# Matmuls of a constant tile in five waits of TensorE, in a kernel of three transformer blocks

**Trace summary.** The page is one execution under the profiler, slowest core; times in us unless marked ns, Lnnn a source line. Parts: engine busy times, 40 slices in busy tenths (PEclk is TensorE's granted clock), DMA queues, the critical chain, the costliest instruction groups (busy, mean ns, idle before and its releaser), DMA issues.

```text
span 1903.6 us, 27030 instructions
## 1 busy us (share of the span) xinstructions
PE 1829.9 (96%) x8975; PEld 1456.3 (77%) x8975; DVE 1333.0 (70%) x1885; ACT 973.8 (51%) x1550; POOL 190.6 (10%) x135
## 2 busy tenths in 40 slices
PE   6999999999999999999999999997998999999998
PEld 5775778888888875678888888886656678888887
DVE  6989677777655899767777655694666477777544
ACT  5569654444433468764444443674655554444322
POOL 0100120000133100120000033100012300000111
PEclk9999999999999999999999999997999999999999
DMA  6220233333234330133333233434000223332332
GB/s 172 68 77 1 67 93 95 99 99 93 77 98 117 84 81 12 34 94 95 99 99 94 76 100 97 107 85 132 1 1 2 88 71 94 99 99 84 86 98 75
DMA packets 285095, 154.46 MB, mean 81 GB/s; under 512 B 16949, under 2 KB 283095, under 8 KB 285015
## 3 DMA queue, kind: packets, MB, share of 16 engines
q1 hardware_dynamic: 284596, 153.26, 27.9%
q10 hardware_dynamic: 419, 0.17, 0.0%
HBM read 151.31 MB, written 2.10 MB: 81 GB/s over the span
## 4 chain that ended last, share of the span: by engine, by line
PE 78%; DVE 10%; issue 6%; ACT 5%; DMA 0%; DVEq 0%; SPq 0%; ACTq 0%
PE bank L534 24%; PE bank L536 23%; PE bank L535 23%; DVE cacc L1647 3%; PE bank L903 1%; DVE w_lo L1510 1%; PE bank L943 1%; DVE nmax L1714 1%; PE bank L922 1%; ACT w_hi L1099 1%; DVE pr L1959 1%; DVE nmax L1943 1%; PE bank L1018 0%; DMA x_in<-in_x 0%; PE bank L683 0%
## 5 line engine op out<-in xcount | busy, mean ns | idle before, releaser
L1099 ACT ACTIVATE w_hi<-raw 128x1024 fp32r<-128x1024 f32 (+1 forms) x337 | 336.2, 1004 | 511.9 <-PE bank L536 507.4
L1510 DVE TENSOR_TENSOR w_lo<-raw,w_hi 128x1024 fp32r<-128x1024 f32 (+1 forms) x337 | 404.0, 1204 | 256.2 <-ACT w_hi L1099 255.3
L534 PE MATMUL bank<-h_hi,w_hi 128*128 128x512 f32 x1448 | 569.6, 393 | 10.9 <-DVE w_lo L1510 10.7
L535 PE MATMUL bank<-h_lo,w_hi 128*128 128x512 f32 x1448 | 564.5, 390 | 0.0
L536 PE MATMUL bank<-h_hi,w_lo 128*128 128x512 f32 x1448 | 564.4, 390 | 0.0
L534 PEld LDWEIGHTS bank<-h_hi,w_hi 128*128 128x128 f32 x1448 | 272.5, 188 | 75.2 <-issue 11.9
L535 PEld LDWEIGHTS bank<-h_lo,w_hi 128*128 128x128 f32 x1448 | 272.3, 188 | 58.3 <-issue 2.2
L536 PEld LDWEIGHTS bank<-h_hi,w_lo 128*128 128x128 f32 x1448 | 272.4, 188 | 56.6
L534 PE MATMUL bank<-a_hi,w_hi 128*128 128x512 f32 x528 | 206.1, 390 | 0.0
L536 PE MATMUL bank<-a_hi,w_lo 128*128 128x512 f32 x528 | 205.5, 389 | 0.0
L535 PE MATMUL bank<-a_lo,w_hi 128*128 128x512 f32 x528 | 205.4, 389 | 0.0
(11 more groups left out here) (313 smaller groups left out, 2217.9 us busy)
## 6 DMA issues: line engine op xcount, KB each, us to landing
raw<-in_w_up SPq DMA_DIRECT2D x132, 512.0 KB, 3.7
raw<-in_w_in SPq DMA_DIRECT2D x39, 512.0 KB, 3.9
raw<-in_w_down SPq DMA_DIRECT2D x48, 384.0 KB, 3.1
raw<-in_w_down SPq DMA_DIRECT2D x48, 320.0 KB, 2.9
raw<-in_w_o SPq DMA_DIRECT2D x16, 512.0 KB, 3.4
raw<-in_cmp_w SPq DMA_DIRECT2D x8, 512.0 KB, 4.0
raw<-in_w_out SPq DMA_DIRECT2D x8, 512.0 KB, 4.3
raw<-in_w_uq SPq DMA_DIRECT2D x8, 288.0 KB, 2.9
```

The lines of the kernel that those rows point to most:

```text
L534: mm(o, wh, mh, start=start, stop=False)
L535: mm(o, wh, ml, start=False, stop=False)
L1099: last = A_(dst(w_hi), src(raw), ACT.Copy)
L1510: last = v.tensor_tensor(dst(w_lo), src(raw), dst(w_hi).bitcast(f32), ALU.subtract)
```

**Starting point.**

- Time, median of 3 runs: 1905.97 us (1904.02 to 1907.99)
- Profiled execution: own time, span: 1905.42 us, 1903.6 us
- TensorE busy: 1829.9 us (96%), 8975 matmuls
- VectorE, ScalarE busy: 1333.0 us (70%), 973.8 us (51%)
- Chain that ended last: PE 78%, DVE 10%, issue 6%, ACT 5%
- Granted TensorE clock, mean: 0.985
- TensorE's wait before the norm's second half: 4.12 us, ended by ScalarE

**Reference program.**

```python
for l in range(DEPTH):                     # two blocks
    h = _rmsnorm(x, g_mix[l])
    p = h @ w_in[l]                        # first weights
    ...
# hybrid layer
blocks = ...                               # 31 windows of 32 tokens, stride 16
flat = blocks.transpose(...).reshape(B, nc, H, CMP_LEN * D)
ckv = jax.nn.gelu(flat @ w1) @ w2          # compress, for k and for v
o_cmp, p_cmp = compressed_attention(qn, ckv[0], ckv[1], t)   # 31 keys, softmax
...                                        # selected, window and sliding attention
mixed = jnp.concatenate([o_nsa, o_swa], axis=-1) @ w_out
h = h + rms_norm(mixed, attn_post_norm)    # mixing's norm
hn = rms_norm(h, ffn_pre_norm)
u = causal_dwconv(hn @ w_up, conv_w, conv_b)
```

**Change tried.** A helper multiplies `ones_r`, a constant 128 x 128 tile of float32r ones, by itself into a bank that holds nothing needed at the time. It is called before the loop of the two blocks (66 times), behind seven of the eight slabs of the compressed hidden layer (20 times each), between the two transposes behind it (15), before the transposes of the compressed softmax (66), and in mixing's norm (56). Waits are added so that the bank is read out before it is overwritten.

```diff
+            def keep_clock(n, b):
+
+                for _ in range(n):
+                    mm(bank[b][:, 0:P], ones_r[:, :], ones_r[:, :], start=True, stop=True)
+
...
+            keep_clock(66, 7)
             with pe.Fori(0, DEPTH) as L:
...
                     last.then_inc(slab_used.sem, 1)
+                    if t == 0 or q < JS // 4 - 1:
+                        keep_clock(20, 3)
...
+            pe.wait_ge(rc_done.sem, len(T_ORDER))
+            pe.wait_ge(sw_done.sem, len(ROPED))
             cmp_hidden(0)
             cmp_hidden(1)
             pe.wait_ge(v2_done.sem, 2 * NT)
             pe.wait_ge(gate_exp.sem, NT)
             cmp_turn(0)
+            keep_clock(15, 6)
             cmp_turn(1)
...
                 if s == 1:
+                    keep_clock(66, 7)
                     for n in range(2 * NT):
                         cmp_turned(n)
...
             last.then_inc(stat_done.sem, 1)
+            pe.wait_ge(mix_done.sem, KD - 2)
+            keep_clock(56, 2)
             pe.wait_ge(rstd_done.sem, rstd_done.at(N, 5))
```

**Outcome.** The kernel now needs 0.80% more time.

The changed kernel takes 1919.29 us (median of 3 runs, 1918.91 to 1920.55) against 1905.97 us: ratio 1.0080, 95% interval 1.0066 to 1.0095. It is slower by 13.3 us; 1901.0 us was forecast.

What follows compares the result with a forecast made beforehand. TensorE was taken to bound the kernel at these five places only between waits, its clock falling to about half; terms -1.7, -3.5, -1.0, -0.8 and +2.0 sum to -5.0 us, giving 1901.0 us, range 1896 to 1910.

Steps and rivals of the forecast that it cites:

- The price of one filler: At all five places: a filler takes about 57 ns at full clock, so 66 take 3.8 us, 56 3.2, 20 1.1.
- strongest rival: All fillers: 118 ns each, overrunning first wait by 3 us, norm's 2.5, hidden layer some 8; about 1913 us; slower: 0.17.
- The first weights: Start of kernel: filler fits the 4.81 us wait; the 4 us at clock 0.57 behind it lose 43%: -1.7 us.
- The scores: Compressed scores: 7.04 us at half clock become 3.6, if the 15 fillers hold the clock: -3.5 us.
- The transposes: Softmax's transposes after the 5.17 us wait: 1.92 us for eight should be about 1.0: -1.0 us.
- The norm: Mixing's norm: 6 us at clock 0.61 lose 2.3, but VectorE is busy for 6.00 of them: -0.8 us.
- The hidden layer: Compressed hidden layer: 20 fillers behind seven of eight slabs, waits often under 1.1 us, slabs start late: +2.0 us.

**Why the prediction was wrong.**

The main cause: a filler costs twice what was reckoned, and so the fillers outlast two of the waits that they were to fill. The prediction put one at 57 ns at full clock. In the changed kernel 66 held TensorE for 7.4 us at full clock, 112 ns each, and for 14.1 us at half clock, 214 ns each (from the first start to the next other matmul). Compared by the starts of the same matmuls, the compressed hidden layer took 7.6 us more and the way from the scores to the softmax's transposes 8.7 us more; together 16.3, less 1.6 in the scores and some 1.2 elsewhere, that is the 13.5 us between the spans.

Runs confirm both places. Without the fillers of the hidden layer the kernel took 1909.9 us, without those before the transposes 1912.2, and with fillers only at the first weights and in the norm 1904.7, all against 1919.3 for the change and 1906.0 before. The waits on semaphores that the change adds stayed in all three, so they are not the cause.

**The price of one filler (the step that failed).** It was read from the compressed scores: 64 matmuls in 7.04 us at clock 0.52, hence 110 ns, hence 57 at full clock, weight load included. But those have a weight tile of 64 x 128 and come in pairs on the two halves of the rows: in the trace before, the second of a pair starts 7 ns behind the first, and the next pair 207 ns later. A pair thus takes 214 ns at half clock, which is the price of one filler there; dividing by 64 priced half a pair. The second half of the estimate, 128 moving columns at the pace of a 512-column matmul, priced the columns and not the load. A run with other shapes showed which one binds: with 64 moving columns a filler still took 112 ns, with a weight tile of 64 columns 60 ns, with half the rows 111 ns. So it is the load of 128 float32r columns, some 110 ns at full clock, that sets the pace, and not the shorter matmul. The Trainium skill says in "TensorE: Matmul & The Clock Gate", section "LDWEIGHTS (loading the stationary operand)", that a load goes by the columns of the weights and not by the rows; an estimate by its formula is 107 ns for 128 columns. The runs agree at full clock; at half clock a filler took twice that. The prediction named this price as its strongest rival, with 118 ns and about 1913 us; the price was near, but the total fell short, since it left out the softmax's place, where the fillers ran at half clock.

**With the reckoned price the forecast comes out in sign, not in full size.** With bfloat16 fillers, same places and counts, each took 56 ns at full clock, and the kernel took 1903.0 us, 0.18% below the kernel before (95% interval 0.08 to 0.28%): about 3.4 us won by the ratio, where 5.0 were forecast. The Trainium skill says in "TensorE: Matmul & The Clock Gate", section "Weight-path perf modes — Fast Weight Load (FWL) and DoubleRow", that there is a faster load for 128 weights of any type but FP32; 56 ns against 112 fits that, but no run here shows the bfloat16 load by itself. With half as many float32r fillers, as long in all as those at full clock, the kernel took 1906.9 us, level with before. So the length is most of the loss. The two runs are still 0.25% apart; some 2 us of that lie between the scores and the end of the softmax's transposes, where float32r fillers ran at half clock throughout.

**The terms, one by one.** The first weights: -1.7 us forecast. The clock held (1.00 where it was 0.57), but the fillers overran the 4.81 us wait, so the first matmul started 2.4 us later and the stage came out 0.7 behind. By the hybrid layer the kernel was 0.8 ahead, within what single runs differ by. With bfloat16 the stage was 1.6 shorter, as forecast.

The scores: -3.5 forecast, on the condition that the 15 fillers ahead hold the clock. They did so up to the scores (1.00), but the clock fell in the midst of them, with TensorE busy, so filling the wait ahead was not enough. They took 1.6 us less than before, but that is not shown to be the fillers' work: with no filler near them they took 1.9 less, and with the same fillers ahead in another run 0.9 less. The 3.77 us with bfloat16 fillers, where 3.6 were expected, may be luck of the same kind.

The transposes: the wait before them was not compared with its fillers, as the first wait was, and the sum had no term for an overrun there. Sixty-six fillers at half clock took 14.1 us, against 5.6 from the matmuls ahead of the wait to the transposes; this is the largest single loss. The transposes themselves, -1.0 forecast, gained 0.4, and 0.9 with bfloat16.

The norm: -0.8 forecast, -0.5 measured, and -0.6 with bfloat16 fillers, which fit. It is VectorE's stretch, as the prediction said, busy 6.00 of 6 us before and after, so the changed kernel made its late start up again, and a full clock won little.

The hidden layer: +2.0 forecast, +7.6 measured. With bfloat16 fillers it took 21.63 us against 19.58, which is +2.0, so at the reckoned price the size was right. Some luck is in that: without any fillers there this stretch took 18.40 us in one run and 19.70 in another.

**What stays open.** Removing each of the two places alone gave 9.4 and 7.1 us by the medians, where in the traces each of the two stretches got 8.7 us shorter. Single traces differ by microseconds elsewhere: the part ahead of the hidden layer took 1291.6 to 1293.1 us in four kernels with the same fillers there, and the attention with the output projection 173.2 to 176.0. So the split between the two is known no better than to a microsecond or two. Why the clock falls within the scores, and each time at another point, was not tested, and so their gain cannot be divided between the fillers and chance. The counts were only halved, all at once; a best count for each place is not known.

**What to carry to other kernels.**

Price a dummy instruction by a row of the same shape and type, weight load included. A matmul over few columns can be paced by its load: 128 moving columns against 128 x 128 float32r weights cost 112 ns here, twice what the columns say. And look at the single starts before dividing a group's time by its count: two matmuls on the two halves of the rows ran side by side here, and the pair cost as much as one whole one. A filler is free only while it is shorter than the wait at the clock that it really gets; count it at half clock where the work ahead of it has already let the clock fall. And before a wait is filled, look at what limits the stage behind it: where VectorE makes the operands, as in the norm here, a full clock bought half a microsecond.

**What the runs showed of the hardware.**

Busy is not the same as full clock. In the changed kernel the granted clock was 1.00 through 28 us of hidden layer and fillers, fell within the scores (64 matmuls of 31 columns, TensorE busy throughout), and stayed at 0.50 during 14 us of float32r fillers without a gap; it rose again in the transposes behind them (0.50 up to 1346 us, 0.71 in the next 4 us, then 1.00). The same float32r fillers held a clock that was already full (1.00 during the 66 at the start). During bfloat16 fillers behind the same scores it did rise: 0.56 in the 3 us around their start, 0.89 in the next 3.5 us, then 1.00. Which property of the two kinds of filler makes the difference was not tested.

The price of a filler went with the clock: a float32r one took 112 ns at 1.00 and 214 ns at 0.50, a bfloat16 one 56 and 107.
